# A decoder layer on eight cores: order of VectorE's, ScalarE's and TensorE's small steps in the memory stage

## The diff under test

In VectorE's slots the head output (`head_out`) moves from behind the chunk's output to the place ahead of the convolution (`conv_piece`), and so do the masked keys (`sample_keys`) of even slots; the masked keys of odd slots stay where they were. In ScalarE's slots the copy of the next sample state (`sample_copy`) moves ahead of the copy of the running state (`state_copy`) and of the head's norm. On TensorE, the wait for the expanded gate columns moves behind the prompt's gate rows and the last head transposes, to the products that read these columns (`g_misc`).

```diff
@@ tensor_program
-        e.wait_ge(dv.h, dv.at(("gexp", 0)))
         drained(("ada", 19))
         g_rows(0)
         head_transposes(3, 9)
 
+        e.wait_ge(dv.h, dv.at(("gexp", 0)))
         g_misc(0)
@@ vector_program
                 if s % 2 == 1 and s <= 17:
                     scores(h, s // 2)
+                if s % 2 == 1 and 5 <= s <= 21:
+                    head_out(h, (s - 5) // 2)
+                if s % 2 == 0 and s + 1 in STEP[h]:
+                    sample_keys(h, STEP[h][s + 1])
                 conv_piece(f)
                 if s % 2 == 0 and 2 <= s <= 18:
                     chunk_out(h, s // 2 - 1)
                 if s == 1:
                     sample_start(h)
                 if s == 3:
                     sample_scores(h)
-                if s % 2 == 1 and 5 <= s <= 21:
-                    head_out(h, (s - 5) // 2)
                 if s % 2 == 1 and s in STEP[h]:
                     sample_state(h, STEP[h][s])
-                if s + 1 in STEP[h]:
+                if s % 2 == 1 and s + 1 in STEP[h]:
                     sample_keys(h, STEP[h][s + 1])
@@ scalar_program
                 if s % 2 == 0 and s <= 16:
                     keys(h, s // 2)
                     decay(h, s // 2)
+                if s + 1 in STEP[h]:
+                    sample_copy(h, STEP[h][s + 1])
+                if s % 2 == 0 and s <= 16:
                     state_copy(h, s // 2)
                 if s == 1:
                     keys(h, 9)
                 if s % 2 == 1 and 3 <= s <= 19:
                     head_norm(h, (s - 3) // 2)
-                if s + 1 in STEP[h]:
-                    sample_copy(h, STEP[h][s + 1])
```

## The program it belongs to

```python
p = u @ w_in
bg, cg, hc, q, k, v, o, gates = jnp.split(p, cuts, axis=-1)
yc, conv_new = _causal_dwconv(cg * hc, conv_buf, w_conv)      # width 3
y_conv = bg * yc
# per chunk and head; the samples do the same from a state C0 of their own
num = (q k^T * dw) @ v + inter * (q @ C)
den = sum(s) + inter * (q @ n)
h = num / max(|den|, exp(-mt))
C_new = dc * C + (wc * k)^T @ v
...
y_mlstm = sigmoid(o) * _layernorm(h) * w_mh_norm
mix = concat([y_conv, y_mlstm]) @ w_out
x = _layernorm(ALPHA * x + (1.0 + g1) * mix) * ln1_g + ln1_b
```

## Baseline

| what | value |
|---|---|
| median of 3 runs | 2283.96 us (2278.54 to 2301.73) |
| profiled execution, its own time | 2287.79 us |
| its span, slowest core (core 5) | 2286.2 us |
| spans of the eight cores | 2246.8 to 2286.2 us |
| busy in the span: PE, DVE, ACT | 85%, 39%, 23% |
| memory stage on core 5 | 478 to 990 us |
| PE busy, 478:600, 600:730, 730:860, 860:990 | 108.87, 119.78, 116.41, 105.58 us |
| DVE busy in the same four stretches | 59.79, 69.67, 69.27, 70.37 us |
| granted clock in them (share of 2.4 GHz) | 0.97, 0.93, 0.95, 0.87 |
| one filler of 16 matmuls, at 916.06 / behind the wait at 908.68 | 2.64 / 4.01 us |
| load of the last quarter of w_out | 49.40 us from 991.58 |
| PE's wait for w_out before its first output block | 13.55 us, until 1021.39 |

### One profiled run, no edit

How to read it: one execution, slowest core, us unless ns; L and a number is a source line. 1 busy time by engine, 2 the same in 40 slices (tenths; PEclk the granted TensorE clock), 3 DMA queues, 4 the chain that set the end, 5 groups by cost and what they waited for, 6 DMA issues and landing times.

```text
span 2286.2 us, 35846 instructions; the slowest of 8 cores (2246.8 to 2286.2 us)
## 1 busy us (share of the span) xinstructions
PE 1945.6 (85%) x12630; PEld 1086.0 (48%) x12630; DVE 900.5 (39%) x2007; ACT 522.0 (23%) x1082; POOL 300.3 (13%) x390
## 2 busy tenths in 40 slices
PE   1238979998898988857785999999999997999997
PEld 1224434455555544423333566666666663444433
DVE  2304522116455564634562433343333441221246
ACT  1103611023333333312453111111111110000012
POOL 1101011001111100014451111111101110001000
PEclk9999989999999999878897999999999998999998
DMA  9989889548889876583229647778625547548576
GB/s 195 187 111 160 153 103 114 75 53 138 153 132 160 123 128 102 120 191 77 99 104 142 74 64 97 108 104 105 81 38 74 75 63 138 101 106 153 115 155 212
DMA packets 327742, 267.35 MB, mean 117 GB/s; under 512 B 59720, under 2 KB 312456, under 8 KB 321544
## 3 DMA queue, kind: packets, MB, share of 16 engines
q0 software_dynamic: 273104, 157.33, 55.4%
q1 hardware_dynamic: 54464, 107.74, 15.2%
HBM read 379.05 MB, written 43.31 MB: 185 GB/s over the span
## 4 chain that ended last, share of the span: by engine, by line
PE 66%; DMA 13%; DVE 9%; issue 5%; ACT 3%; another core or an unknown queue 1%; POOL 1%; DVEq 1%; ACTq 0%; POOLq 0%; SPq 0%
PE ps L880 28%; PE ps L933 14%; PE ps L619 9%; PE ps L602 7%; DMA R<-w_ada 5%; DMA W<-w_out 2%; DMA D<-w_down 2%; PE ps L745 2%; PE ps L522 1%; DMA R<-w_in 1%; DMA R1b<-w_ada 1%; DMA R<-w_up 1%; DVE Cst L1239 1%; PE ps L511 1%
## 5 line engine op out<-in xcount | busy, mean ns | idle before, releaser
L933 PE MATMUL ps<-D,zT 128*128 128x512 bf16 (+1 forms) x1584 | 351.6, 384 | 15.4 <-DMA D<-w_down 15.4
L619 PE MATMUL ps<-uT,R 128*128 128x364 bf16 x1920 | 335.9, 333 | 0.0
L880 PE MATMUL ps<-uT,WC 128*128 128x364 bf16 x1728 | 267.9, 316 | 0.0
L880 PE MATMUL ps<-uT,WB 128*128 128x364 bf16 x1728 | 267.9, 316 | 0.0
L933 PEld LDWEIGHTS ps<-D,zT 128*128 128x128 bf16 (+1 forms) x1584 | 156.1, 100 | 210.6 <-issue 35.6
L619 PEld LDWEIGHTS ps<-uT,R 128*128 128x128 bf16 x1920 | 189.1, 101 | 127.8 <-issue 27.6
L880 PEld LDWEIGHTS ps<-uT,WC 128*128 128x128 bf16 x1728 | 167.0, 97 | 99.4
L880 PEld LDWEIGHTS ps<-uT,WB 128*128 128x128 bf16 x1728 | 166.7, 97 | 98.9
L602 PE MATMUL ps<-R,uT 128*128 128x512 bf16 (+1 forms) x576 | 134.1, 389 | 4.4 <-ACT uT L1657 4.4
L1523 DVE TENSOR_SCALAR abuf<-abuf,small 128x4 f32<-128x4 f32 x44 | 10.1, 229 | 303.8 <-ACT abuf L1919 303.8
L511 PE MATMUL ps<-identb,xn 128*128 128x128 bf16 (+1 forms) x416 | 36.3, 258 | 96.1 <-DVE xn L972 57.6
(11 more groups left out here) (310 smaller groups left out, 2277.8 us busy)
## 6 DMA issues: line engine op xcount, KB each, us to landing
R<-w_ada POOLq DMA_DIRECT2D x32, 1024.0 KB, 25.3
WB<-w_up POOLq DMA_DIRECT2D x18, 1024.0 KB, 15.4
WC<-w_up POOLq DMA_DIRECT2D x18, 1024.0 KB, 15.0
XT<-xp SPq DMA_DIRECT2D x16, 1024.0 KB, 11.3
R<-w_in POOLq DMA_DIRECT2D x16, 1024.0 KB, 20.4
C0f<-C SPq DMA_DIRECT2D x64, 256.0 KB, 4.5
o_sC<-C0f SPq DMA_DIRECT2D x64, 256.0 KB, 4.1
R<-w_in POOLq DMA_DIRECT2D x24, 512.0 KB, 11.6
```

Source lines behind the costliest of these rows:

```text
L619: m = e.matmul(PSt[bank][:, 0:bn], lhsT=WT[SLOT[u]][:, k, c0:c0 + 128], rhs=uT[:, k, b0:b0 + bn], start=(k == 0), stop=(k == KC - 1))
L880: m = e.matmul(PSt[bank][:, 0:bn], lhsT=WT[SLOT[u]][:, k, c0:c0 + 128], rhs=uT[:, k, b0:b0 + bn], start=(k == 0), stop=(k == KC - 1))
L933: m = e.matmul(PSt[bank][0:rows, :], lhsT=zT[:, g * 11 + k, col_of(t):col_of(t) + rows], rhs=WT[SLOT[u]][:, k, :], start=(g == 0 and k == ...
```

## Measured

Change in run time: -0.52%.

| | before | after |
|---|---|---|
| median | 2283.21 us (20 runs, 2272.79 to 2495.13) | 2268.86 us (20 runs, 2263.72 to 2469.26) |
| ratio, 95% interval | | 0.9948 [0.9927, 0.9968] |
| memory stage, first filler to last sample product, mean of 8 cores | 511.5 us (508.6 to 515.1) | 499.5 us (497.2 to 503.1) |
| PE's waits in it (gaps above 0.15 us), mean of 8 cores | 59.5 us | 51.4 us |
| extra time of its fillers, over 2.59 us a block (2.64 us alone, 5.11 for two at the full clock), mean of 8 cores | 28.7 us | 25.7 us |

The kernel is 0.52% faster, 11.9 us of 2283.21. The medians in the table are of all 20 runs and lie 14.4 us apart; the ratio leaves out the slow runs, in which the cores of one half of the chip had a lower clock and the time was some per cent longer. The rows of the stages come from one profiled execution of each kernel.

The account below looks back on a forecast made before the run. The prediction took VectorE's order, not its load, as what counts for TensorE's memory-stage waits; about 5, 8 to 12 and 1 to 4 us, less 2, were summed to about 14: 2270 us, 8 in 10 between 2257 and 2286.

Parts of the forecast that it names:

- The sum: Memory stage: head output, copies and keys, and slow blocks, less modulation weights, win about 14 us; 2270 us predicted.
- the first two terms: Memory-stage waits: about 5 us back from the head output, 8 to 12 us from copies and masked keys.
- Behind each awaited result stands a second wait: Memory stage: behind each of three results moved forward, TensorE meets a wait not moved, such as bank 7.
- The head output's term: Odd slots with a convolution: state product starts some 1.5 us earlier in four or five of eight waits, about 5 us.
- The term of copies and keys: Even slots: copy and masked keys ahead of the state's update return about 2 us at five or six places, 8 to 12.
- The count at the sample product: Even slots: bank 7 is free at 912.43, keys had ended at 914.40, so about 2 us come back per place.
- Slow blocks, 1 to 4 us: Memory stage: shorter gaps give back part of the slow blocks behind them (4.01 against 2.64 us), 1 to 4 us.
- modulation weights, 2 us: Memory stage: PE then awaits modulation weights longer, which takes 2 us off the gain.
- The stage's end carries over: End of memory stage: its gain carries over, since the last w_out quarter (49.40 us) is loaded only then.
- the gate rows win nothing: Gate rows: moving their wait wins nothing, since TensorE waits 13.55 us for weights behind them.
- The other side: ScalarE: late state transfer delays running state's copy, some 1 us in 25 places: 2309 us; slower by over 1% 0.06.

## Looking back

### Why the prediction was right, and which of its terms were not

**The sum.** It was forecast that the change wins about 14 us, all in the memory stage, and that this reaches the end in full: 2270 us. Measured were 2268.86 us, a ratio of 0.9948 [0.9927, 0.9968] or 11.9 us. The main cause: in the memory stage TensorE waits less for small results of VectorE and ScalarE, 51.4 us instead of 59.5 as a mean of eight cores, and loses 3.0 us less in input-projection blocks that run slow (25.7 instead of 28.7). The stage, from 511.5 to 499.5 us, is 12.0 us shorter; the output projection (190.6 and 190.8 us) and the up-projection (674.6 us both) took the same.

The terms of the forecast, about 5 us for the head output, 8 to 12 for copies and keys, 1 to 4 for slow blocks, less 2 for longer waits for modulation weights, add up to 12 to 19 us, so that 14 lay in their lower part. Measured, term for term: the waits other than for weights fell by 8.9 us (57.2 to 48.3) where the first two terms have 13 to 17, slow blocks gave 3.0, waits for weights cost 0.9, and 1.0 us of the stage is in none of these. The idle time won was put too high by 4 us or more, and the total came near since 14 was a low sum and the weights cost less than was taken off; to that extent it was luck.

**Behind each awaited result stands a second wait.** This step held. With the full change the wait for the sample state's bf16 copy fell from 21.5 to 1.0 us and that for the head output from 19.1 to 13.6, yet all waits fell by 8.1 us only. The state product's wait for PSUM bank 7, which the sample state's update frees behind the convolution, rose from 4.4 to 14.9 us. With this update put ahead of the convolution as well, that wait fell to 1.9 us and the stage to 493.5 us, 6.0 less; most of what was won at that product was handed on too, as all waits but those for weights fell by 2.9 us.

**The head output's term, about 5 us.** With the head output alone moved, the stage took 506.2 us, 5.4 less than before: 3.3 us from the two waits (23.5 to 20.2), 2.3 us from slow blocks, less 1.2 us of longer waits for weights, the rest elsewhere. The term counted the waits alone, so its measure is 3.3 us: the right mechanism, a little too large.

**The term of copies and keys, 8 to 12 us, was too large.** With these two alone moved, the stage took 510.0 us, 1.5 less than before, or 4.9 less without the waits for weights, which were 3.4 us longer in that execution; on top of the head output they were worth 6.7 (506.2 to 499.5). In waits other than for weights they won 3.0 us alone (57.2 to 54.2) and 5.6 on top of the head output (53.9 to 48.3). The count at the sample product was right, and even low: its waits fell from 32.8 to 19.0 us. What the forecast left out is the next even slot. A TensorE that leaves the sample step early meets the same convolution one step on: the waits for the head output and for the sample state's update rose from 23.5 to 32.3 us without the head output's move, and from 20.2 to 28.6 with it. So 8 to 9 of 14 us were handed on, and the forecast booked them as won. It also took the masked key's move as free: with the change, the running state's update, which that product waits for, starts 0.37 to 0.38 us later in the even slots in question.

**Copy and keys are worth something only together.** The forecast used this silently, since it took the later of the two as what ends the wait. With the copies alone moved, the wait for the masked keys rose from 11.3 to 34.1 us; with the keys alone moved, the wait for the copy rose from 21.5 to 29.9. Alone, neither brought idle time back: all waits together rose from 59.5 to 61.7 us with the copies and to 64.1 with the keys. (The stage took 513.8 us with the copies, and with the keys 515.4 in one execution and 509.1 on four cores of another, so that its length is not told from the 511.5 before.)

**Slow blocks, 1 to 4 us, and modulation weights, 2 us.** Measured were 3.0 us won and 0.9 us lost (2.2 to 3.1). Two windows of core 5 before show what a block behind a wait costs, the block after a wait of 5.04 us and the one after it (us, busy times, granted clock, DMA share, GB/s):

```profile
911.23:915.20 3.97, 3.97 (x20) 2.20 (x19) 2.12 (x9) 2.02 (x6) 0.00 (x0) 0.65 0.16 55
916.06:918.70 2.64, 2.64 (x18) 1.53 (x18) 1.55 (x5) 0.62 (x1) 0.00 (x0) 1.00 0.00 0
```

At a granted clock of 0.65, a mix of its two levels (1.2 and 2.4 GHz), the block took 4.01 us, and at the full one 2.64; before the slow one TensorE had been idle for 5.04 us. Behind the first 40 us of the stage, the single blocks above 3 us fell from 121 to 115 on the eight cores together (17 to 13 on core 5). The Trainium skill, in "TensorE: Matmul & The Clock Gate", section "A second HAM failure mode: psum-queue depth-cycling", describes a kernel whose short idle times between groups, as PSUM banks cycle, send the clock back and forth between the levels; by the windows above, this trace agrees.

**The stage's end carries over, and the gate rows win nothing.** Both held. From the last sample product to the first matmul of the output projection, eight cores took, as a mean, 9.7 us before and 9.6 after. The wait of the gate rows for the expanded columns (2.4 us on core 5) went, the last head transposes then waited 4.0 us instead of 2.1, and the wait for weights right behind went from 13.6 to 14.4 us. The load of w_out's last quarter started at 981.75 instead of 991.58 us and took 47.33 instead of 49.40.

**The other side, a late state transfer that holds ScalarE ahead of the running state's copy,** did not happen: TensorE's waits for the sample's copy were 1.0 us in all, and no new wait for the running state's copy shows among them.

Still open: why the waits with the copies alone rise by 2.2 us when they should only change names, and how much one kernel's stage differs from execution to execution, as each but the kernel with the keys alone was profiled in one; the two of that kernel lie 6 us apart (509.1 on four cores, 515.4 on eight).

### What to carry to other kernels

Before a result is moved forward, list every other semaphore that the waiting engine meets between this wait and its next long block, with the time at which each is freed; the gain at this place is the distance to the next of them, and what is won here has still to pass the next slot's waits. Two inputs of one product have to be moved together: either alone renames the wait, and the sum of the waits can grow. Read such a change by the waits of its stage on all cores first and by the stage's length second: a kernel whose time could not be told from before (1.0002 [0.9961, 1.0044]) had 3.3 us less in the two waits that were touched, while the stage of one and the same kernel differed by 6 us between two executions.

### What the runs showed of the hardware that was not expected

The length of a gap did not tell whether the next block ran slow: on core 5 after the change, two blocks behind a wait of 2.55 us took 2.63 us, while one behind 2.56 us took 4.20 us and one behind 0.46 us, which followed the narrow products of a modulation, took 3.59 us.

The same program, in the same execution, waited very differently for the same loads: with the head output alone moved, one core waited 12.5 us for modulation weights and two cores not at all.
